# Attention scores by 64-row matmuls on unpadded keys, and another order for the last two attention tiles

## The chip, the cores and the metric

The kernel runs on the eight cores of one Trainium2 chip. Each core works on its own half of one prompt stream and on one of eight sample streams; no core waits for another. The metric is the device time of the slowest core in microseconds (us).

## The reference

Two layers over a residual stream of 1024 channels. Layer A is a recurrent block (short convolution, gated linear recurrence, output projection). Layer B, where the change lies, is attention with 16 query heads of 64 channels over 2 key/value heads, in windows of 128 keys and the own chunk, with a learned sink per head and a distance penalty (ALiBi):

```python
q, gate = b_queries(x, b_norm, b_w_in, q_norm)      # rms-normed projection, 16 heads x 64
s = q . k - slope_h * |distance|                     # per head; 8 query heads share one key head
p = exp(s - m) / (sum exp(s - m) + exp(sink_h - m))
o = p @ v
x = x + (o * silu(gate)) @ b_w_out                   # 1024 x 1024
```

The prompt streams attend over two chunks before their own; a sample stream has 16 new rows, which attend over 128 cached keys and their own 16.

## The kernel before

**Tiles.** A core has 18 tiles of layer B of 128 rows (numbers 0 to 17, `NV = 18`). Tile 0 gives only keys and values, tiles 1 to 16 are prompt rows, and tile 17 is the sample tile: 16 real rows, padded to 128. Keys sit in a ring of four slots `K2`; the cached keys of the sample stream are in `K2C`.

**Layer A** runs first, as steps 0 to 105 of one software pipeline over blocks of 384 columns. The first three iterations of layer B are laced into its last steps, with a `prologue` at step 89 on ScalarE and GpSimd. GpSimd's prologue writes zeros to `KD` and `KDC` and ones to `VA` and `VAC`.

**Layer B** is an iteration `i` that each engine walks in its own written order; semaphores tie them together. Iteration `i` works on three tiles at once: projections of tile `f = i` ("front"), attention of tile `a = i - 2`, and the output projection of tile `o = i - 3`. Iterations 3 to 20 are run alone, after layer A. Iteration 18 has no front, 19 is attention for the sample tile and output projection for tile 16, 20 only the output projection of the sample tile.

In an iteration attention goes in four steps `st` of four heads:
- TensorE `scores(st)`: 8 matmuls, keys by queries, into the 1024 columns of `PS`. The keys are stored twice and padded with zeros to 128 rows, once for even and once for odd heads, since two heads lie on top of each other in the transposed queries `QNT`. So each matmul is 128 rows x 128 columns.
- ScalarE `expo(st)` (line 616): exp of all 1024 columns into `PX` (named PE in the trace).
- GpSimd (line 1014): times the table `EAB` of the penalty into `PTT`.
- TensorE `values(st)` (lines 415, 417): 8 matmuls of 65 columns into `PV`.
- VectorE `attn(st)`: sink, reciprocal, scaling (line 842), times gate `SGB` into `OG` (line 845).

The other work of an iteration, in the order of each engine:
- TensorE: `scores(0)`, both halves of the query projection, `scores(1)`, keys and values of the front, `values(0)`, `scores(2)`, `out_proj(0)`, `out_proj(1)` (line 430), `values(1)`, `scores(3)`, gate projection first half, `values(2)`, second half, `values(3)`.
- ScalarE: `expo(0)`, three passes for the gate (625 to 627), squares (630), `expo(1)`, squares of the keys, `ssb` (591, it waits for the load of tile `f + 2`), `expo(2)`, root of the norms (596, 597), `normb` (600), `expo(3)`.
- VectorE: gate times projection (853), `attn(0)`, sums of squares (863), values (872), `resid(0)` (849), `attn(1)`, `resid(1)`, queries (796), `attn(2)`, keys (802, 812), `attn(3)`.
- SyncE issues the transfers: transpose of `OG` into `OGT` (303), load of tile `f + 2` (288), transpose of keys (318), of queries (324), of the next inputs (295), store of the result (336).

`out_proj` writes `P1`, which the gate projection uses too: it waits until the gate of tile `o + 2` is taken up (`s_sgb`), and the next user of `P1` waits for `resid`.

Of the kernel before, what the change touches and what calls it, by code (L numbers as in the profile page):

```python
# [13 lines left out]
NCH = 8  # L14
# [33 lines left out]
def build(seq=SEQ):  # L48
# [51 lines left out]
    EAB = sb("EAB", [128, 2, N_HEADS, 128], BF16)  # L100
# [39 lines left out]
    K2 = sb("K2", [128, NAH, 2, 2, 128], BF16); VA = sb("VA", [128, NAH, 2, 65], BF16)  # L140
    K2C = sb("K2C", [128, 2, 2, 128], BF16); VAC = sb("VAC", [128, 2, 65], BF16)
    KN = sb("KN", [128, 128])
    KOUT = sb("KOUT", [128, 128]); VOUT = sb("VOUT", [128, 128])
    KD = sb("KD", [128, 2, 2, 128], BF16)
# [3 lines left out]
    KDC = XCb[:, :, :].rearrange("p a b -> p (a b)")[:, 0:512]  # L148
# [34 lines left out]
    s_eab, s_kdz, s_vaz, s_kdc = sem("s_eab"), sem("s_kdz"), sem("s_vaz"), sem("s_kdc")  # L183
# [10 lines left out]
    s_sc, s_exp, s_pt, s_pvm, s_den, s_og = sem("s_sc"), sem("s_exp"), sem("s_pt"), sem("s_pvm"), sem("s_den"), sem("s_og")  # L194
    s_wob, s_y = sem("s_wob"), sem("s_y")
# [22 lines left out]
    def sp():  # L218
# [78 lines left out]
        def iteration(i):  # L297
            f, o = i, i - 3
            if 1 <= o < NV:
# [11 lines left out]
            if f == 5:  # L311
                e.wait_ge(s_kdc, 1)
                e.dma_start_transpose(out=K2C[:, :, :, :].rearrange("p k r t -> p (k r) t"), in_=KDC).then_inc(s_k2c, 16)
            if 0 <= g < NV:
# [3 lines left out]
                e.dma_start_transpose(out=K2[:, g % NAH].rearrange("p k r t -> p (k r) t"),  # L318
# [57 lines left out]
    def pe():  # L376
# [4 lines left out]
        def iteration(i):  # L381
# [6 lines left out]
            def scores(st):  # L388
# [14 lines left out]
                ins.then_inc(s_sc, 1)  # L403

            def values(st):
# [8 lines left out]
                for jj in range(4):  # L414
                    e.matmul(PV[:, jj * 65:(jj + 1) * 65], PTT[st % 2][:, jj * 128:(jj + 1) * 128], VAp[:, kvh, :],
                             start=True, stop=False)
                    ins = e.matmul(PV[:, jj * 65:(jj + 1) * 65], PTT[st % 2][:, 512 + jj * 128:512 + (jj + 1) * 128],
# [15 lines left out]

            if att:
                scores(0)
# [751 lines left out]
```

## Time and profile before

| | us |
|---|---|
| median of 3 runs | 870.33 (868.75 to 870.37) |
| profiled execution, its own time | 872.8 |
| its span, first to last instruction, slowest core (5) | 871.7 |
| spans of the eight cores | 852.6 to 871.7 |
| layer A and the laced iterations | up to about 571 |
| iterations 3 to 17 | about 571 to 825 |
| iterations 18 to 20 | about 825 to 871.7 |

In the profile PE is TensorE's matmul, PEld its weight load, DVE VectorE, ACT ScalarE, POOL GpSimd, SP or SPq SyncE's queue. Over the span PE is busy 71%, DVE 71%, ACT 62%, POOL 60%. L followed by a number is a line of the kernel. PEclk is TensorE's granted clock as a share of 2.4 GHz.

### The profile page before, as it was taken

How to read it: one execution, taken by the hardware profiler on the slowest of the kernel's cores; microseconds unless marked ns; L12 is line 12 of the kernel's file. 1: busy time of each engine (PE TensorE's matmuls, PEld its weight loads, DVE VectorE, ACT ScalarE, POOL GpSimd, SP SyncE). 2: the span in 40 equal slices, each digit the busy share in tenths (PEclk: the TensorE clock that was granted, in tenths of full speed). 3: DMA queues.
4: the chain of work that ended last, by engine and by line, in shares of the span. 5: the costliest groups of instructions: out<-in, count | busy, mean ns of one | idle time of the engine just before them, and what ended most of it. 6: DMA issues, size and time to landing. Idle time of an engine off the chain costs nothing.

```text
span 871.7 us, 13678 instructions; the slowest of 8 cores (852.6 to 871.7 us)
## 1 busy us (share of the span) xinstructions
PE 619.3 (71%) x3777; PEld 325.5 (37%) x3777; DVE 616.7 (71%) x1090; ACT 543.6 (62%) x820; POOL 522.7 (60%) x523
## 2 busy tenths in 40 slices
PE   0336476256476777989798966869898888989765
PEld 0112233023133434545454532335554454545432
DVE  3225778387878897989888964448788687688743
ACT  4435886287785977777777672356775766765530
POOL 1214878568878798878787873244454455445451
PEclk9856877687877997999999999889999999999977
DMA  8767844814235151526252424784555665563221
GB/s 157 136 75 181 166 112 98 155 54 129 86 95 126 33 157 49 158 98 154 87 135 102 122 83 129 135 193 92 138 105 127 126 112 127 109 128 91 62 67 40
DMA packets 128912, 98.74 MB, mean 113 GB/s; under 512 B 102479, under 2 KB 110567, under 8 KB 128839
## 3 DMA queue, kind: packets, MB, share of 16 engines
q1 hardware_dynamic: 119223, 87.91, 41.8%
q0 software_dynamic: 9616, 9.96, 8.1%
q8 instruction: 33, 0.54, 0.3%
q14 instruction: 40, 0.33, 0.2%
HBM read 64.67 MB, written 18.19 MB: 95 GB/s over the span
## 4 chain that ended last, share of the span: by engine, by line
issue 22%; PE 21%; POOL 18%; ACT 15%; DMA 12%; DVE 10%; SPq 1%; POOLq 0%; DVEq 0%; ACTq 0%
POOL TI L1024 5%; PE PW L547 5%; POOL A L1031 4%; DMA XNT<-XNK 4%; PE P L423 3%; PE XP L503 3%; DMA WG<-wgx 3%; PE P L430 3%; PE PG L533 3%; ACT PE L616 2%; POOL XCb L1042 2%; ACT A L700 2%; DMA OGT<-OG 2%; POOL HG L1054 2%; DVE SS L863 2%
## 5 line engine op out<-in xcount | busy, mean ns | idle before, releaser
L1014 POOL TENSOR_TENSOR PTT<-PE,EAB 128x1024 bf16<-128x1024 f32 x68 | 145.1, 2135 | 144.5 <-ACT PE L616 144.5
L503 PE MATMUL XP<-XNT,WinX 128*128 128x387 bf16 (+1 forms) x704 | 156.2, 376 | 41.6 <-DMA XNT<-XNK 40.3
L907 DVE SCALAR_TENSOR_TENSOR TI<-XP,PVT,TI 128x384 f32<-128x384 f32 (+1 forms) x264 | 154.2, 592 | 9.2 <-ACT TI L665 8.0
L1042 POOL CAST XCb<-TI 128x384 bf16<-128x384 f32 (+1 forms) x88 | 75.6, 859 | 109.6 <-DVE TI L907 109.5
L516 PE MATMUL GR<-XCb,WG 128*128 128x384 bf16 (+1 forms) x176 | 50.0, 371 | 126.5 <-POOL XCb L1042 77.7
L423 PE MATMUL P<-WinB,XNT 128*128 128x512 bf16 x544 | 129.6, 388 | 11.8 <-DVE QN L796 6.6
L616 ACT ACTIVATE PE<-PS,MNEG 128x1024 f32<-128x1024 f32 x68 | 75.2, 1105 | 92.0 <-PE PS L401 92.0
L936 DVE TENSOR_TENSOR_SCAN TI<-LA,HC,TI 128x384 f32<-128x384 f32 (+1 forms) x88 | 118.4, 1346 | 3.5 <-POOL TI L1024 3.5
L503 PEld LDWEIGHTS XP<-XNT,WinX 128*128 128x128 bf16 x704 | 78.4, 112 | 111.8 <-issue 78.5
L1024 POOL TENSOR_TENSOR TI<-A,TI 128x384 f32<-128x384 f32 (+1 forms) x88 | 105.3, 1197 | 22.8 <-ACT A L700 22.7
L665 ACT ACTIVATE TI<-XP,PVT 128x384 f32<-128x384 f32 (+1 forms) x88 | 58.2, 661 | 84.8 <-PE XP L503 73.7
L947 DVE SCALAR_TENSOR_TENSOR TI<-GI,TI 128x384 f32<-128x384 f32 (+1 forms) x88 | 47.6, 540 | 73.4 <-ACT GI L673 73.2
L1031 POOL TENSOR_TENSOR A<-LA 128x384 f32<-128x384 f32 (+1 forms) x88 | 84.1, 956 | 0.0
L671 ACT ACTIVATE GR<-GR,BAH 128x384 f32<-128x384 f32 (+1 forms) x88 | 48.0, 545 | 54.0 <-PE GR L516 53.5
L533 PE MATMUL PG<-XNT,WinG 128*128 128x384 bf16 (+1 forms) x384 | 75.2, 343 | 6.6 <-DVE SG L914 6.3
L423 PEld LDWEIGHTS P<-WinB,XNT 128*128 128x128 bf16 x544 | 51.6, 99 | 69.7 <-issue 19.0
L547 PE MATMUL PW<-WoutA,HG 128*128 128x512 bf16 (+1 forms) x288 | 68.0, 379 | 8.6 <-DVE XR L962 7.1
L845 DVE TENSOR_TENSOR OG<-TMPO,SGB 128x256 bf16<-128x256 f32 x68 | 70.4, 1035 | 2.3
L516 PEld LDWEIGHTS GR<-XCb,WG 128*128 128x128 bf16 x176 | 14.4, 102 | 153.3 <-issue 150.0
L430 PE MATMUL P<-WoutB,OGT 128*128 128x512 bf16 x272 | 67.5, 406 | 4.9 <-DMA OGT<-OG 4.9
L401 PE MATMUL PS<-QNT,K 128*128 128x128 bf16 x528 | 41.8, 223 | 28.7 <-ACT PE L616 27.8
L677 ACT ACTIVATE LA<-GR,CH 128x384 f32<-128x384 f32 (+1 forms) x88 | 58.7, 667 | 0.0
(126 smaller groups left out, 1080.9 us busy)
## 6 DMA issues: line engine op xcount, KB each, us to landing
XS<-xt SPq DMA_DIRECT2D x32, 512.0 KB, 3.9
x1d<-XR SPq DMA_DIRECT2D x18, 512.0 KB, 3.2
XR<-xt SPq DMA_DIRECT2D x17, 512.0 KB, 3.4
BST<-w_in_b SPq DMA_DIRECT2D x16, 512.0 KB, 4.6
XS<-x1d SPq DMA_DIRECT2D x9, 512.0 KB, 5.2
X<-x1d SPq DMA_DIRECT2D x9, 512.0 KB, 5.2
yp<-XS SPq DMA_DIRECT2D x8, 512.0 KB, 2.8
yp<-X SPq DMA_DIRECT2D x8, 512.0 KB, 2.9
```

The lines of the kernel that those rows point to most:

```text
L423: ins = e.matmul(P[:, half * 512:(half + 1) * 512], X1T[f % 3][:, kc, :], WinB[:, kc, c0 + half * 512:c0 + (half + 1) * 512], start=(kc == ...
L430: ins = e.matmul(P1[:, half * 512:(half + 1) * 512], v3(OGT)[:, kc, :], WoutB[:, kc, half * 512:(half + 1) * 512], start=(kc == 0), stop=( ...
L503: ins = e.matmul(XP[s % NXP][:, 0:n + 3], WinX[:, kc, c * 128:(c + 1) * 128], XNT[k % 2][:, kc, X0 - 3:X0 + n], start=(kc == 0), stop=(kc ...
L533: ins = e.matmul(PG[j % 2][:, 0:n], WinG[:, kc, cj * 128:(cj + 1) * 128], XNT[kj % 2][:, kc, X0:X0 + n], start=(kc == 0), stop=(kc == NCH ...
L547: ins = e.matmul(PW[0:n, :], HG[:, (8 * (kt - FULL0) + kc) % NHG, off:off + n], WoutA[:, kc, f * 512:(f + 1) * 512], start=(kc == 0), stop ...
L616: e.activation(PX[st % 2][:, :], PS[:, :], AF.Exp, bias=MNEG[:, 0:1])._wait_ge(s_sc, g + 1).then_inc(s_exp, 1)
L907: e.scalar_tensor_tensor(TI[:, g % NTI, 0:n], XP[g % NXP][:, t:t + n], PVT[:, 8 * t + cg:8 * t + cg + 1], TI[:, g % NTI, 0:n], ALU.mult, A ...
L936: ins = e.tensor_tensor_scan(t[:, 0:n], l[:, 0:n], t[:, 0:n], HC[:, cj:cj + 1], ALU.mult, ALU.add)
L1014: e.tensor_tensor(PTT[st % 2][:, :].rearrange("p (b j q) -> p b j q", b=2, j=4), PX[st % 2][:, :].rearrange("p (b j q) -> p b j q", b=2, j=4),
L1024: e.tensor_tensor(TI[:, j % NTI, 0:n], A2[:, j % NA2, 0:n], TI[:, j % NTI, 0:n], ALU.mult)._wait_ge(s_ti, j + 1).then_inc(s_b, 1)
L1031: e.tensor_tensor(A2[:, j % NA2, 0:n], LA[:, j % NLA, 0:n], LA[:, j % NLA, 0:n], ALU.mult)._wait_ge(s_ea, j + 1).then_inc(s_a2, 1)
L1042: e.tensor_copy(XCb[:, g % NXC, 0:n], TI[:, g % NTI, 0:n])._wait_ge(s_cv, 3 * g + 3).then_inc(s_xcb, 1)
```

## The change

Four edits belong together for the scores:

1. The keys are no longer padded. `KD`, `K2`, `K2C` and `KDC` are half as large: both copies of a key head (for even and odd heads) lie in one 128-row block, 64 rows each. The DMA transposes of the keys move half as many columns.
2. `scores(st)` uses 64 rows: even heads take rows 0 to 63, odd heads rows 64 to 127. The columns of `PS` are reordered so that even heads write its first bank and odd heads its second, and the two follow each other in turn.
3. `EAB` is laid out in the same new order, so GpSimd's multiply reads it in one run; `values(st)` picks its columns from the new places.
4. The zeroing of `KD` and `KDC` in GpSimd's prologue is gone, and with it the wait for layer A's last matmul of that kind (`s_i`).

And for the end:

5. Iteration 18: ScalarE does `expo(1)` before the gate's passes, and TensorE runs `scores(0)`, `scores(1)`, `values(0)`, `scores(2)`, `out_proj(0)`, `values(1)`, `scores(3)`, `out_proj(1)`, `values(2)`, `values(3)`. VectorE runs `attn(0)`, gate, `attn(1)`, `resid(0)`, `attn(2)`, `resid(1)`, `attn(3)`.
6. Iteration 19: the sample tile is done with 16 columns in place of 128, all 16 heads in one pass: 32 matmuls of 16 columns, one exp of 512 columns, four multiplies of 128 columns on GpSimd, 2 x 16 matmuls of 65 columns with 16 output rows, and two rounds of four VectorE operations on 16 rows. Its results are transposed in two halves. Only after that comes tile 16's output projection.
7. Iteration 20: the output projection of the sample tile with 16 rows, its 8 matmuls of the first half of the heads ahead of the 8 of the second.

```diff
-                for bank, Kt in ((0, K2p), (1, K2c)):
+                for kind, Kt in ((0, K2p), (1, K2c)):
                     for jj in range(4):
-                        oc, par = (h0 + jj) // 2, (h0 + jj) % 2
-                        ins = e.matmul(PS[:, bank * 512 + jj * 128:bank * 512 + (jj + 1) * 128], Kt[:, kvh, par, :],
-                                       v3(QNT[a % 3])[:, oc, :], start=True, stop=True)
+                        oc, par = (h0 + jj) // 2, jj % 2
+                        col = par * 512 + kind * 256 + (jj // 2) * 128
+                        ins = e.matmul(PS[:, col:col + 128], Kt[64 * par:64 * par + 64, kvh, :],
+                                       v3(QNT[a % 3])[64 * par:64 * par + 64, oc, :], start=True, stop=True)
                 ins.then_inc(s_sc, 1)
+            def sample_scores(h):
+                ...
+                for kind, Kt in ((0, K2p), (1, K2c)):
+                    for jj in range(8):
+                        oc, par = 4 * h + jj // 2, jj % 2
+                        col = par * 512 + h * 128 + kind * 64 + (jj // 2) * NS
+                        ins = e.matmul(PS[:, col:col + NS], Kt[64 * par:64 * par + 64, h, :],
+                                       v3(QNT[a % 3])[64 * par:64 * par + 64, oc, 0:NS], start=True, stop=True)
+            def sample_values(h):
+                P = (P0, PS)[h]
+                ...
+                for jj in range(8):
+                    c0 = (jj // 4) * 512 + (jj % 4) * 65
+                    col = (jj % 2) * 128 + (jj // 2) * NS
+                    e.matmul(P[0:NS, c0:c0 + 65], PTT[h][:, col:col + NS], VAp[:, h, :], start=True, stop=False)
+                    ins = e.matmul(P[0:NS, c0:c0 + 65], PTT[h][:, col + 64:col + 64 + NS], VAc[:, h, :],
+                                   start=False, stop=True)
+            def sample_out():
+                for g in range(2):
+                    e.wait_ge(s_ogs[g], 16)
+                    if g == 0:
+                        e.wait_ge(s_y, 2 * (NV - 2))
+                    for half in range(2):
+                        for kc in range(4 * g, 4 * g + 4):
+                            ins = e.matmul(P1[0:NS, half * 512:(half + 1) * 512], OGTS[:, kc, :],
+                                           WoutB[:, kc, half * 512:(half + 1) * 512], start=(kc == 0), stop=(kc == NCH - 1))
+                        if g == 1:
+                            ins.then_inc(s_wob, 1)
+            if i == NV:
+                scores(0)
+                scores(1)
+                values(0)
+                scores(2)
+                e.wait_ge(s_ogt, 16 * o)
+                e.wait_ge(s_sgb, min(o + 2, NV - 1))
+                out_proj(0)
+                values(1)
+                scores(3)
+                out_proj(1)
+                values(2)
+                values(3)
+                return
+            if i == NV + 1:
+                sample_scores(0)
+                sample_scores(1)
+                sample_values(0)
+                sample_values(1)
+                e.wait_ge(s_ogt, 16 * o)
+                e.wait_ge(s_y, 2 * (o - 1))
+                out_proj(0)
+                out_proj(1)
+                return
```

SyncE, transposes of the sample tile and of the keys; GpSimd, prologue and sample tile:

```diff
+            if i == NV + 1:
+                for h in range(2):
+                    e.wait_ge(s_og, 4 * (NV - 2) + h + 1)
+                    e.dma_start_transpose(out=OGTS[:, 4 * h:4 * h + 4, :],
+                                          in_=QN[0:NS, 512 * h:512 * h + 512]).then_inc(s_ogs[h], 16)
-                e.dma_start_transpose(out=K2[:, g % NAH].rearrange("p k r t -> p (k r) t"),
+                e.dma_start_transpose(out=K2[:, g % NAH],
                                       in_=KD[:, :, :, :].rearrange("p k r t -> p (k r t)")).then_inc(s_k2t[g % NAH], 16)
...
-            e.memset(KD[:, :, :, :].rearrange("p k r t -> p (k r t)"), 0.0).then_inc(s_kdz, 1)
-            e.wait_ge(s_i, NG)
-            e.memset(KDC, 0.0).then_inc(s_kdz, 1)
...
+            if a == NV - 1:
+                ...
+                for h in range(2):
+                    e.wait_ge(s_pvm, 4 * b - 1 + h)
+                    e.wait_ge(s_exp, 4 * b + 1)
+                    for z in range(2):
+                        ins = e.tensor_tensor(half(PTT[h][:, 0:256], z), half(PX[0][:, 256 * h:256 * h + 256], z),
+                                              EAB[:, 2 * h + z, :, :, :, 0:NS].rearrange("p r k j q -> p (r k) j q"), ALU.mult)
+                    ins.then_inc(s_pt, 1)
```

## Rows read from the trace of the kernel before

**Rows 1.** Busy time by stretch, core 5: window, busy by engine, PEclk, DMA share, GB/s

```profile
707.60:724.10 16.50, 14.71 (x121) 8.31 (x120) 12.88 (x26) 11.04 (x14) 8.52 (x4) 1.00 0.65 121
...
860.00:871.70 11.70, 6.00 (x16) 2.10 (x16) 1.38 (x2) 0.00 (x0) 0.00 (x0) 0.65 0.15 28
```

**Rows 2.** Chain that ended last: start, us, what; eleven such pieces

```profile
616.61 1.35 DVE SS L863
...
783.38 1.34 DVE SS L863
```

**Rows 3.** Timeline of one iteration, core 5: start, us, engine, line, what

```profile
707.66 0.61 PE L401 MATMUL PS<-QNT,K 128*128 128x128 bf16 x8
...
714.59 2.12 POOL L1014 TENSOR_TENSOR PTT<-PE,EAB 128x1024 bf16<-128x1024 f32 x1 [2.97 <-ACT PE L616]
714.63 2.37 DVE L845 TENSOR_TENSOR OG<-TMPO,SGB 128x256 bf16<-128x256 f32 x1
...
721.35 2.13 POOL L1014 TENSOR_TENSOR PTT<-PE,EAB 128x1024 bf16<-128x1024 f32 x1 [0.50 <-ACT PE L616]
```

**Rows 4.** The same iteration: the load of a later tile and who waits

```profile
711.07 0.43 SPq L288 DMA_DIRECT2D XS<-x1d  x1
...
716.49 1.06 ACT L591 ACTIVATE XNK<-XS 128x1024 bf16<-128x1024 f32 x1 [1.80 <-DMA XS<-x1d]
```

**Rows 5.** Timeline of one iteration on core 3

```profile
696.27 1.06 ACT L591 ACTIVATE XNK<-XS 128x1024 bf16<-128x1024 f32 x1 [0.23 <-DMA XS<-x1d]
...
701.29 0.42 DVE L845 TENSOR_TENSOR OG<-TMPO,SGB 128x256 bf16<-128x256 f32 x1
...
702.70 2.12 POOL L1014 TENSOR_TENSOR PTT<-PE,EAB 128x1024 bf16<-128x1024 f32 x1 [2.07 <-ACT PE L616]
```

**Rows 6.** Timeline at the end of layer A, GpSimd's prologue

```profile
508.66 0.52 POOL L1001 MEMSET KD<- 128x512 bf16 x1
...
511.08 1.00 DVE L936 TENSOR_TENSOR_SCAN TI<-LA,HC,TI 128x256 f32<-128x256 f32 x1 [0.65 <-POOL TI L1024]
```

**Rows 7.** TensorE's short matmuls: line 401 (ns min/median/max), and seven in a row

```profile
L401 PE MATMUL PS<-QNT,K x528: 216/219/314, 571.0 to 853.7; 128*128 128x128 bf16 x176
...
718.56 0.19 PE L415 MATMUL PV<-VA,PTT 128*128 128x65 bf16 x1
...
718.74 0.19 PE L415 MATMUL PV<-VA,PTT 128*128 128x65 bf16 x1
```

**Rows 8.** Timeline of iteration 18: first scores, gate, last gated result

```profile
825.15 0.61 PE L401 MATMUL PS<-QNT,K 128*128 128x128 bf16 x8 [0.19 <-issue]
...
830.13 1.22 DVE L853 TENSOR_TENSOR SGB<-SGB,P 128x1024 f32<-128x1024 f32 x1 [3.05 <-ACT SGB L627]
...
843.85 0.42 DVE L845 TENSOR_TENSOR OG<-TMPO,SGB 128x256 bf16<-128x256 f32 x1
```

**Rows 9.** Chain that ended last, from 825 on

```profile
832.26 5.92 PE P L430 x16
...
848.67 4.55 PE P L430 x16
...
859.63 3.09 DMA OGT<-OG
...
862.96 6.02 PE P L430 x16
869.01 0.69 DVE X L849
```

**Rows 10.** Groups by line and shape: busy, mean ns; idle before

```profile
L1024 POOL TENSOR_TENSOR TI<-A,TI 128x288 f32<-128x288 f32 x8 | 7.2, 898 | 5.8 <-ACT A L700 5.8
...
L962 DVE TENSOR_TENSOR XR<-XR,PW 16x512 f32<-16x512 f32 x2 | 1.4, 676 | 4.1 <-PE PW L547 4.1
...
L616 ACT ACTIVATE PE<-PS,MNEG 128x1024 f32<-128x1024 f32 x68 | 75.2, 1105 | 92.0 <-PE PS L401 92.0
```

**Rows 11.** Issue to landing of the transposed keys, over all iterations

```profile
DMA to landing us min/median/max: 2.4/5.4/6.9
```

More of the change, by code:

```diff
@@ L194, in build @@
     s_sc, s_exp, s_pt, s_pvm, s_den, s_og = sem("s_sc"), sem("s_exp"), sem("s_pt"), sem("s_pvm"), sem("s_den"), sem("s_og")
+    s_ogs = [sem("s_ogs%d" % i) for i in range(2)]
     s_wob, s_y = sem("s_wob"), sem("s_y")
@@ L298, in iteration @@
             f, o = i, i - 3
-            if 1 <= o < NV:
+            if 1 <= o < NV - 1:
                 e.wait_ge(s_og, 4 * o)
@@ L312, in iteration @@
                 e.wait_ge(s_kdc, 1)
-                e.dma_start_transpose(out=K2C[:, :, :, :].rearrange("p k r t -> p (k r) t"), in_=KDC).then_inc(s_k2c, 16)
+                e.dma_start_transpose(out=K2C[:, :, :], in_=KDC).then_inc(s_k2c, 16)
             if 0 <= g < NV:
@@ L432, in out_proj @@
                 ins.then_inc(s_wob, 1)
+            if i == NV:
[22 more added lines that the diff above has]
+                return
+            if i == NV + 2:
+                sample_out()
+                return
             if att:
@@ L617, in expo @@
                              bias=MNEG[:, 0:1])._wait_ge(s_sc, g + 1).then_inc(s_exp, 1)
+            if a == NV - 1:
+                e.wait_ge(s_pt, 4 * b)
+                e.activation(PX[0][:, 0:512].rearrange("p (h r x) -> p r h x", h=2, r=2),
+                             PS[:, :].rearrange("p (r u) -> p r u", r=2)[:, :, 0:256].rearrange("p r (h x) -> p r h x", h=2),
+                             AF.Exp, bias=MNEG[:, 0:1])._wait_ge(s_sc, 4 * b + 1).then_inc(s_exp, 1)
+                return
             if att:
                 expo(0)
+            if i == NV:
+                expo(1)
             if 1 <= p < NV:
@@ L630, in iteration @@
                 e.activation(SQ[:, 0:D], P0[:, :], AF.Square)._wait_ge(s_q, f).then_inc(s_qsq, 1)
-            if att:
+            if att and i < NV:
                 expo(1)
@@ new lines, in gate_b @@
+            def gate_b():
+                e.tensor_tensor(SGB[p % 3][:, :], SGB[p % 3][:, :], P1[:, :], ALU.mult)._wait_ge(s_sig, p).then_inc(s_sgb, 1)
+            def resid(h):
+                n = NS if o == NV - 1 else 128
+                e.tensor_tensor(X1[o % NX1][:n, h * 512:(h + 1) * 512], X1[o % NX1][:n, h * 512:(h + 1) * 512],
+                                P1[:n, h * 512:(h + 1) * 512], ALU.add)._wait_ge(s_wob, 2 * (o - 1) + h + 1).then_inc(s_y, 1)
+            if i == NV:
+                attn(0)
+                gate_b()
+                attn(1)
+                resid(0)
+                attn(2)
+                resid(1)
+                attn(3)
+                return
@@ L852, in iteration @@
+            if i == NV + 1:
+                sample_attn(0)
+                sample_attn(1)
+                resid(0)
+                resid(1)
+                return
             if 1 <= p < NV:
-                e.tensor_tensor(SGB[p % 3][:, :], SGB[p % 3][:, :], P1[:, :], ALU.mult)._wait_ge(s_sig, p).then_inc(s_sgb, 1)
+                gate_b()
             if att:
@@ L1008, in iteration @@
             a = i - 2
-            if 1 <= a < NV:
+            if a == NV - 1:
+                b = a - 1
+                half = lambda T, z: T.rearrange("p (m z j q) -> p m z j q", m=4, z=2, j=2)[:, :, z]
+                for h in range(2):
[5 more added lines that the diff above has]
+                    ins.then_inc(s_pt, 1)
+            elif 1 <= a < NV:
                 for st in range(4):
```

68 lines of the change are left out of this document (48 added, 20 removed).

## The prediction

> **What bounds the kernel now.** I read the busy times by stretch first, then the chain that ended last, then the timeline of single iterations. Of the 871.7 us, about 254 are iterations 3 to 17 and 46.5 the last three. In a plain iteration no engine is full: in 16.5 us TensorE is busy 14.7, VectorE 12.9, ScalarE 11.0 and GpSimd 8.5, at a granted clock of 1.00 [rows 1]. So a loop of waits sets the pace. The chain passes line 863 eleven times, from 616.61 to 783.38 us: ten periods of 16.68 us on average [rows 2]. A change is worth only what it takes out of the loop that closes last.
>
> There are two such loops, nearly equal, and the chain shows only one of them, since it follows semaphores and not the wait of VectorE behind GpSimd. That wait is seen in line 845: it takes 0.42 us alone but 2.37 us when it starts just after a multiply of GpSimd (714.63 against 714.59), and ends when that ends [rows 3, 5].
>
> Loop A: `scores(0)` (0.61) - `expo(0)` - three gate passes - squares - `expo(1)` - GpSimd's second multiply (2.12), which holds VectorE's line 845 - sums of squares - norms - `normb` - `expo(3)` - GpSimd's fourth multiply, 721.35 to 723.48 - `values(3)` - `scores(0)` of the next tile [rows 3]. Every piece starts when the one before ends.
>
> Loop B has no score matmul in it: last gated result - transpose and load issued, 711.07 - load lands, ScalarE starts line 591 at 716.49 after 1.80 us of idling on it - `expo(2)` - GpSimd's third multiply, which holds line 845 of `attn(1)` - `resid(1)` - VectorE's queries, keys, `attn(3)` [rows 4]. The load takes 5.4 us from issue here. On core 3 in another iteration it came in time (idle 0.23 us), line 845 of `attn(1)` took 0.42 us, and still GpSimd's fourth multiply sat idle 2.07 us for `expo(3)` [rows 5]: there loop A alone set the pace. On core 5, the slowest, both close within some tenths of a us.
>
> At the end another thing rules. Iterations 18 to 20 have no projections that fill TensorE: the clock falls (mean 0.65 of 2.4 GHz in the last stretch [rows 1]), and three output projections of 16 matmuls stand in the chain with 5.92, 4.55 and 6.02 us, one of them for 16 rows of which the other 112 are padding [rows 9].
>
> **The change part by part**, against the profiled execution: 872.8 us with a span of 871.7, 2.5 us above the median of 870.33.
>
> *Prologue.* Two memsets of 0.52 us go; they start 0.46 us apart, so 0.92 us of GpSimd [rows 6]. VectorE's scan after them waited 0.65 us for GpSimd. The rest of the time VectorE would still be busy with what stands before. Bounds 0 and -0.9; I take **-0.5**, near the wait seen.
>
> *Scores, duration.* A group is 8 matmuls in 0.61 us, each 0.219 from start to end, so they start 0.056 apart [rows 3, 7]. No row shows 64-row matmuls. From below: if an even and an odd one run side by side, the pitch is that of short matmuls. Seven matmuls of 65 columns start within 0.18 us, 0.030 apart, each with its own weight load [rows 7]; 7 x 0.030 + 0.219 = 0.43, so -0.18 a group. From above: if they don't overlap, 0. If TensorE must also empty between the two kinds, one matmul's time in flight beyond its pitch, 0.219 - 0.056 = 0.16 us, is paid twice a group: +0.32. I take -0.18.
>
> A rule of the Trainium skill speaks against this edit: "Changing tiling mode (not just tile) drains the TensorE" ("TensorEngine Tiling (Array Packing)", Key Properties). By it each of the 68 groups would pay two such emptyings; the sum with them is the second rival.
>
> *Scores, worth.* Only `scores(0)` lies in loop A. `scores(1)` runs beside the gate passes; `scores(2)` and `scores(3)` stand on TensorE ahead of `resid(0)` and `values(1)`, which end within 0.1 us of VectorE's own path, so there a gain is hidden and a loss would show. Loop B gives nothing, so core 5 gets the 0.18 only where its load is quick. Bounds for the 13 iterations 3 to 15: 0 and 13 x -0.18 = -2.3; I take half, **-1.2**. Iterations 16 and 17 have no load; in 16 loop A alone counts (-0.2), in 17 `scores(2)` and `scores(3)` too, as the last multiply waits for them (-0.5): **-0.7**.
>
> *Smaller key transposes.* From issue to landing they take 2.4 us alone and up to 6.9 behind the load [rows 11]. Half the columns saves part of it. It lands 6 us before its tile's scores want it, and it is issued after the load. Taken at **0**; below it lies the third rival.
>
> *Contiguous table.* GpSimd's multiply is 2.12 us for 1024 columns [rows 3]; the same elements are read. 0.
>
> *Iteration 18*, by durations of rows, from `scores(0)` at 825.15 [rows 8]. `expo(0)` 825.6 to 826.7, `scores(1)`, `expo(1)` 827.3 to 828.4 (1.1 each [rows 10]). Three gate passes, 3.3 us, to 831.7; VectorE's gate 1.22, to 833.1 (before: 830.13 to 831.35 [rows 8]). So the added order makes the gate later, and `out_proj(0)`, which waits for it, starts at 833.25, not 832.1. It runs at the low clock, 8 x 0.427 (512 columns at 1.2 GHz) = 3.4, to 836.7. `values(1)` and `scores(3)` to 837.9, no longer behind `out_proj(1)`; `expo(3)` to 839.0; multiply 2.13, to 841.2; `values(3)` to 842.0 while VectorE does `attn(2)` and `resid(1)`; `attn(3)` to 843.6. Before it ended at 844.27 [rows 8]. **-0.7.**
>
> *Iteration 19.* Before, attention of the sample tile took until 859.5: four full steps with an output projection of 4.55 us in their midst [rows 9]. Now: 32 matmuls of 16 columns, 0.030 apart at the high clock and twice that at the low one: 1.0 to 1.9, I take 1.3, to 843.3. Exp of 512 columns 0.7, to 844.1. GpSimd: 898 ns for 288 columns and 2120 for 1024 [rows 3, 10] make 1.66 ns a column and 0.42 fixed, so 0.63 each; they overlap a little, two in 1.1 us, to 845.2. `sample_values(0)` with its wait 1.3, to 846.5. Four VectorE operations 0.15, 0.18, 0.68, 0.68 (512 columns on 16 rows took 676 ns [rows 10]; rows save nothing) and gaps, 1.8, to 848.3; the second half to 850.1. Transposes are issued then and land after 2.4 [rows 11], the second at 852.6.
> Meanwhile tile 16's transpose is issued at 843.7 and lands after 3.1 [rows 9], 846.8. Its output projection starts after `sample_values(1)`, 847.5, and takes 5.3 between 4.55 and 6.02 [rows 9]: 852.8. `resid(1)` to 853.6.
>
> *Iteration 20.* `sample_out` needs the transposes (852.6) and `resid(1)` (853.6). 16 matmuls of 512 columns at the high clock, since TensorE was just busy for 5 us: 16 x 0.213 + 0.17 = 3.6, to 857.3; at the low clock up to 6.0 [rows 9]. Residual 0.69, to 858.0, and the store with issue 2.0 (before: 869.70 to 871.7). End at **860.0**, so the three iterations give **-11.7**. Bounds: clock high throughout -14, low in `sample_out` and double price of GpSimd's small pieces -8.
>
> Where the stalls go: the 5 us of idle TensorE ahead of the last projection [rows 9] are filled by tile 16's projection, and the last wait is now `resid(1)` of tile 16, 1.0 us later than the second transpose.
>
> Sum: -0.5 - 1.2 - 0.7 - 11.7 = **-14.1**; 872.8 - 14.1 = 858.7 for an execution like the profiled one, and 870.33 - 14.1 = **856** for the median.
>
> **The rivals.**
> 1. *The end gives only half.* `sample_out` and the small steps run at the low clock: +2.4 for the projection, +1 for scores and values, +1.2 for GpSimd's pieces. 856.2 + 4.6 = 861. For it: 0.65 of clock in the last stretch [rows 1]. Against: that stretch began with 5 us of idling, the new one does not.
> 2. *TensorE empties at each change of kind, or the pairs don't overlap.* Before `scores(0)` the emptying is already covered: the last short matmul ends as it begins. `scores(2)` and `scores(3)` lose 0.14 net each; +0.3 an iteration over 15, and the -1.9 of the scores are lost: 856.2 + 6 = 862. For it: the rule above; against: no row.
> 3. *The load gets quicker.* If the key transposes share the DMA engines with the load instead of following it, half of them gone gives loop B up to 0.4 us in each of 12 iterations, and loop A's -0.18 counts in full: 856.2 - 4.8 - 1.1 = 850. For it: the load takes 5.4 us [rows 4]. Against: the keys always land after it.
> 4. *Slower.* One mechanism: a change of kind costs more than a whole matmul's time. At 0.45 us a change, 0.9 - 0.18 in each of `scores(2)`, `scores(3)` and `scores(0)` gives some 1.1 to 2 us in each of 15 iterations, 870.3 - 12.2 + 17 = 875. It decides from about 0.35 us a change. TensorE has 1.8 us of room in 16.5 [rows 1], so the first of it would vanish there.
>
> **How the numbers follow.** Forecast 0.55, rival 1 0.16, rival 2 0.16, rival 3 0.10, rival 4 0.03. Predicted 856. Range 849.5 to 863: rival 3 below, rivals 1 and 2 above. A change within 0.2% (1.7 us) can't be told from none here. Faster 0.96, same 0.01, slower 0.03.
>
> **What the new profile would show.** Line of the scores: a group in 0.43 us, the next kind of matmul right behind. Periods of line 863 at 16.5 to 16.6. Last `attn(3)` of tile 16 some 18.5 us after iteration 18's first scores, end at 35 us after them (before 46.5). `sample_out` 3.6 us, waiting for `resid(1)`. Wrong would be: gaps of 0.1 to 0.2 us around each score group, a period over 16.9, or the last projection waiting for its second transpose.

## The result and the profile after

| | before | after |
|---|---|---|
| median of the runs | 870.15 us (868.75 to 870.37, 4 runs) | 855.46 us (854.17 to 862.52, 4 runs) |
| ratio | | 0.9854, 95% interval 0.9816 to 0.9892 |
| profiled execution, slowest core | 872.8 us, span 871.7 (core 5) | 854.9 us, span 853.8 (core 2) |

Predicted were 856 us and a range of 849.5 to 863. The gain is 14.7 us, forecast 14.1.

Cores differ by up to 20 us within one execution, so I cut each core's trace at two marks and take means over the eight: the first exponential of iteration 3, and the last sums of squares (iteration 17). The second profile of each kernel is from the experiments below.

| stage, mean of 8 cores, us | before, two profiles | after, two profiles | forecast change |
|---|---|---|---|
| start to the exponential of iteration 3 | 562.5, 560.3 | 556.6, 556.5 | -0.5 |
| from there to the sums of squares of iteration 17 | 244.5, 245.6 | 242.5, 243.1 | -1.9 |
| from there to the end | 55.2, 55.3 | 45.6, 45.4 | -11.7 |

So the middle came about as forecast, the end gave 9.7 instead of 11.7, and the start gave 4 to 6 instead of half a microsecond. The mean core gained about 17 us by these stages, more than the 14.7 of the slowest core's median.

A score group in the timeline of core 2, TensorE (answers to [rows 3, 7]):

```profile
717.48 0.40 PE L410 MATMUL PS<-QNT,K 64*128 64x128 bf16 x8
717.81 3.63 PE L474 MATMUL P<-WinB,XNT 128*128 128x512 bf16 x16
721.37 0.40 PE L410 MATMUL PS<-QNT,K 64*128 64x128 bf16 x8
721.70 1.05 PE L532 MATMUL PM<-Wkv,XNT 128*128 128x256 bf16 x8
```

Read the starts, not only the durations. A score matmul still takes 0.216 us from start to end, so eight in 0.40 start (0.40 - 0.216) / 7 = 0.026 apart: even and odd heads run side by side. But eight at 0.026 are 0.21 us, and the key projection starts 0.33 after the first score: 0.12 is lost there. Ahead of the group, 16 projection matmuls of 0.216 would be done at 721.27, and the score starts at 721.37: 0.10 more. Before, the next kind came 0.45 after the first score (719.02 to 719.47 on the same core), which is 8 x 0.056, with no gap. TensorE's time for a group is thus about 0.43 us against 0.45: only the result comes sooner, by 0.2.

The chain of core 2 runs from the sums of squares of iteration 4 to those of iteration 16, 12 periods in 199.13 us, 16.6 each (answer to [rows 2]):

```profile
593.23 1.34 DVE SS L985
...
792.36 1.34 DVE SS L985
```

Busy time by stretch, core 2: one late iteration, and the last 11.7 us (answer to [rows 1]):

```profile
709.63:726.54 16.91, 14.83 (x122) 7.55 (x121) 13.45 (x27) 11.21 (x15) 8.62 (x4) 1.00 0.55 118
842.10:853.80 11.70, 8.05 (x31) 2.88 (x29) 4.17 (x7) 0.00 (x0) 0.00 (x0) 0.89 0.16 54
```

The granted clock of the last stretch is 0.89 where it was 0.65. The turn from iteration 17 to 18, timeline of core 2 (answer to [rows 8]):

```profile
817.08 0.40 PE L410 MATMUL PS<-QNT,K 64*128 64x128 bf16 x8
...
818.71 4.39 POOL L1143 TENSOR_TENSOR PTT<-PE,EAB 128x1024 bf16<-128x1024 f32 x2 [4.97 <-ACT PE L694]
818.73 2.38 DVE L928 TENSOR_TENSOR OG<-TMPO,SGB 128x256 bf16<-128x256 f32 x1
...
821.24 1.24 SPq L306 DMA_TRANSPOSE OGT<-OG  x1
...
824.65 0.16 DVE L922 TENSOR_TENSOR SMO<-PV,SINKE 128x4 f32<-128x4 f32 x1 [3.54 <-DMA OGT<-OG]
...
828.26 3.27 PE L481 MATMUL P<-WoutB,OGT 128*128 128x512 bf16 x8 [5.94 <-DVE SGB L952]
```

These rows show a collision that I hadn't forecast: the last gated result of tile 15 (line 928) starts 0.02 us after GpSimd's first multiply and takes 2.38 us instead of 0.42. SyncE can issue the transpose of `OG` only then, `attn(0)` waits 3.54 us for it, and gate and projection come behind that. This happened on all 8 cores of the second profile and on 6 of 8 of the first, at the turn to iteration 17 or 18, and on none in the two profiles of before. Only the turn to iteration 18 lies in the end stage: there it stood on 5 cores of the first profile and on 7 of the second.

The sample tile and the end, timeline of core 2 (answer to [rows 9]):

```profile
836.75 0.69 ACT L699 ACTIVATE PE<-PS,MNEG 128x512 f32<-128x512 f32 x1 [3.49 <-PE PS L424]
837.12 0.42 DVE L928 TENSOR_TENSOR OG<-TMPO,SGB 128x256 bf16<-128x256 f32 x1
837.58 1.57 POOL L1135 TENSOR_TENSOR PTT<-PE,EAB 128x128 bf16<-128x128 f32 x4 [2.12 <-ACT PE L699]
...
841.18 5.36 PE L481 MATMUL P<-WoutB,OGT 128*128 128x512 bf16 x16 [0.51 <-DMA OGT<-OG]
...
846.57 0.69 DVE L956 TENSOR_TENSOR X<-X,P 128x512 f32<-128x512 f32 x1 [1.09 <-PE P L481]
...
847.41 3.61 PE L450 MATMUL P<-WoutB,XNK 128*16 128x512 bf16 x16 [0.87 <-DVE X L956]
...
851.06 0.68 DVE L956 TENSOR_TENSOR X<-X,P 16x512 f32<-16x512 f32 x1 [0.19 <-PE P L450]
851.81 0.34 SPq L344 DMA_DIRECT2D ys<-X  x1
```

Four full steps of the sample tile have become one exponential of 0.69 us and four small multiplies of 1.57 together, and tile 16's projection fills what was idle time. As forecast, the last projection takes 3.6 us and waits for `resid(1)` (0.87).

### The profile page after: what moved, and what is told of

Read it like the earlier page. It is cut to its first block, busy times and chain, and to the rows that moved or that the text cites. A ratio compares the mean times of both kernels' runs of the same rounds, so it can differ in the third digit from the quotient of the medians.

```text
span 853.8 us, 13649 instructions; the slowest of 8 cores (836.0 to 853.8 us)
## 1 busy us (share of the span) xinstructions
PE 605.1 (71%) x3777; PEld 306.6 (36%) x3777; DVE 612.9 (72%) x1082; ACT 539.7 (63%) x817; POOL 515.5 (60%) x521
## 4 chain that ended last, share of the span: by engine, by line
issue 22%; PE 19%; POOL 18%; ACT 15%; DMA 13%; DVE 11%; SPq 2%; POOLq 0%; DVEq 0%; ACTq 0%
POOL TI L1152 5%; PE PW L625 4%; POOL A L1159 4%; PE P L474 4%; DMA XNT<-XNK 3%; DMA X<-x1d 3%; DMA WG<-wgx 3%; PE PG L611 3%; PE XP L581 3%; DMA OGT<-OG 2%; ACT A L786 2%; DMA GAIN<-anorm 2%; POOL HG L1182 2%; POOL XCb L1170 2%; DVE SS L985 2%
## 5 line engine op out<-in xcount | busy, mean ns | idle before, releaser
L1143 POOL TENSOR_TENSOR PTT<-PE,EAB 128x1024 bf16<-128x1024 f32 x64 | 137.4, 2149 | 136.3 <-ACT PE L694 136.3
L581 PE MATMUL XP<-XNT,WinX 128*128 128x387 bf16 (+1 forms) x704 | 151.6, 367 | 40.8 <-DMA XNT<-XNK 38.7
L694 ACT ACTIVATE PE<-PS,MNEG 128x1024 f32<-128x1024 f32 x64 | 70.6, 1104 | 79.0 <-PE PS L410 79.0
L581 PEld LDWEIGHTS XP<-XNT,WinX 128*128 128x128 bf16 x704 | 76.6, 110 | 108.0 <-issue 72.2
L928 DVE TENSOR_TENSOR OG<-TMPO,SGB 128x256 bf16<-128x256 f32 x64 | 66.7, 1042 | 2.2
L481 PE MATMUL P<-WoutB,OGT 128*128 128x512 bf16 x256 | 61.3, 394 | 6.6 <-DVE SGB L952 5.9
L1182 POOL TENSOR_TENSOR HG<-TI,SG 128x384 bf16<-128x384 f32 (+1 forms) x48 | 46.6, 971 | 15.1 <-PE PW L625 9.8
```

The costliest lines, as they stand in the source:

```text
L581: ins = e.matmul(XP[s % NXP][:, 0:n + 3], WinX[:, kc, c * 128:(c + 1) * 128], XNT[k % 2][:, kc, X0 - 3:X0 + n], start=(kc == 0), stop=(kc ...
L694: e.activation(PX[st % 2][:, :], PS[:, :], AF.Exp, bias=MNEG[:, 0:1])._wait_ge(s_sc, g + 1).then_inc(s_exp, 1)
L928: e.tensor_tensor(OG[:, st * 256:(st + 1) * 256], T_[:, :], SGB[a % 3][:, st * 256:(st + 1) * 256], ALU.mult)._wait_ge(s_den, 3 * g + 3).t ...
L1143: e.tensor_tensor(PTT[st % 2][:, :], PX[st % 2][:, :], EAB[:, st, :, :, :, :].rearrange("p r k j q -> p (r k j q)"), ALU.mult)._wait_ge(s_ ...
```

## The experiments

All stages are means over eight cores of one profile. Two kernels with the same instructions in the same order differ by up to 2.5 us in the middle and 1.8 in the end, so a single mean carries about 1 us; where it matters I average kernels. "Late gated result" means the 2.4 us of line 928 at the turn to iteration 17 or 18.

| kernel | ratio to before, 95% | first | middle | end | cores with the late gated result |
|---|---|---|---|---|---|
| before, again | 1.0003 (0.9971 to 1.0035) | 560.3 | 245.6 | 55.3 | 0 |
| changed, again | 0.9827 (0.9787 to 0.9867) | 556.5 | 243.1 | 45.4 | 8 |
| keys padded | 0.9821 (0.9773 to 0.9868) | 556.1 | 243.9 | 43.2 | 0 |
| pairs apart | 0.9875 (0.9816 to 0.9934) | 554.5 | 244.7 | 46.8 | 7 |
| pairs apart, two lines | one run, 856.3 us | 558.4 | 242.2 | 45.0 | 6 |
| one row group | one run, 860.2 us | 558.6 | 245.5 | 41.8 | 0 |
| old end | 0.9955 (0.9915 to 0.9996) | 557.3 | 242.5 | 55.7 | 8 |
| old order of iteration 18 | 0.9815 (0.9770 to 0.9860) | 556.6 | 243.7 | 44.6 | 8 |
| zeroing kept | 0.9873 (0.9846 to 0.9900) | 557.4 | 243.5 | 45.4 | 8 |
| GpSimd after `attn(3)` | 0.9829 (0.9800 to 0.9857) | 555.9 | 243.2 | 44.2 | 0 |
| that, and the sample's sum in other banks | 0.9802 (0.9780 to 0.9824) | 557.3 | 242.6 | 42.6 | 0 |
| the same with padded keys | 0.9825 (0.9785 to 0.9865) | 560.3 | 245.1 | 42.4 | 0 |

### Keys padded again

The edit, shortened:

```diff
-Kt[64 * par:64 * par + 64, kvh, :], v3(QNT[a % 3])[64 * par:64 * par + 64, oc, :]
+Kt[:, kvh, par, :], v3(QNT[a % 3])[:, oc, :]
+e.memset(KD, 0.0); e.wait_ge(s_i, NG); e.memset(KDC, 0.0)
```

> The changed kernel with the keys padded to 128 rows again (four matrices of 128 x 128 a tile, the zeroed tables, 128-row score matmuls), and everything else, the layout of the scores and the new end too, as changed. Theory of the prediction: a group of eight scores takes 0.61 us again and not 0.40, its latency stands on the loop, so the stretch from the first exponential of iteration 3 to the last sum of squares of iteration 17 grows by 2.0 us (242.5 to about 244.5), the end by 0.4 (three groups and the sample's), the total to 858.0. Rival (TensorE empties at each change between 64-row and 128-row matmuls, so the halves give nothing): the stage stays at 242.5 and the total at 855.5; in its trace the next kind then starts right after a group, at 0.44 to 0.46 us from the first score, where it is 0.33 in the changed kernel. Both say that the group's neighbours start without an extra gap here.

The group took 0.61 us again with the next kind at 0.45, and the middle grew by 0.8 to 1.4. But the end, expected 0.4 longer, shrank by 2.3, and the total is the changed kernel's. The turn to iteration 18, timeline of core 1, shows most of the reason:

```profile
814.79 0.42 DVE L931 TENSOR_TENSOR OG<-TMPO,SGB 128x256 bf16<-128x256 f32 x1
814.98 4.31 POOL L1149 TENSOR_TENSOR PTT<-PE,EAB 128x1024 bf16<-128x1024 f32 x2 [5.18 <-ACT PE L694]
815.04 0.61 PE L410 MATMUL PS<-QNT,K 128*128 128x128 bf16 x8 [1.30 <-ACT PE L694]
815.35 2.03 SPq L306 DMA_TRANSPOSE OGT<-OG  x1
```

VectorE now starts 0.19 us ahead of GpSimd; in the changed kernel it is 0.02 behind. The difference is the 0.2 us by which the quicker scores let GpSimd start sooner. What they win in the middle, they lose at this turn. By means over the cores, `attn(3)` of tile 16 ends 18.8 us after iteration 18's first scores here and 20.3 in the changed kernel (both profiles). The other 0.8 us are in tile 16's output projection, 4.4 against 5.2 us. It runs partly at the low clock, for a part that differs from core to core: 4.1 us at a granted clock of 0.88 on one core of the changed kernel's second profile, 6.3 at 0.56 on another.

The cores say the same without another kernel. Five profiles share the changed end and its scores (changed twice, zeroing kept, pairs apart twice). In them the end takes 46.2 us on the 30 cores with the late result at the turn to iteration 18, and 43.9 on the 10 without.

### Pairs apart, and apart on two lines

The edit of the second kernel, shortened. The first has the same order of matmuls in one loop, on one line:

```diff
-for kind, Kt in ((0, K2p), (1, K2c)):
-    for jj in range(4):
+for kind, Kt, jj in ((0, K2p, 0), (0, K2p, 2), (1, K2c, 0), (1, K2c, 2)):
+    ins = e.matmul(PS[:, col:col + 128], Kt[0:64, kvh, :], v3(QNT[a % 3])[0:64, (h0 + jj) // 2, :], ...)
+for kind, Kt, jj in ((0, K2p, 1), (0, K2p, 3), (1, K2c, 1), (1, K2c, 3)):
+    ins = e.matmul(PS[:, col:col + 128], Kt[64:128, kvh, :], v3(QNT[a % 3])[64:128, (h0 + jj) // 2, :], ...)
```

> The changed kernel with the eight 64-row matmuls of a score group ordered as four of the upper rows and then four of the lower ones, instead of in turn. Theory of the prediction (two row groups work at the same time only when they alternate): the pitch goes from 0.026 back to 0.05 to 0.06 us, the group from 0.40 to 0.60, the stage of iterations 3 to 17 grows by about 2.0 us, the total goes to 857.5 to 858. Rival (it is the half height itself, not the overlap, that is quicker): pitch 0.026, 855.5, no change. Second rival (alternating is not needed, the queue reaches past a matmul that waits for its rows): pitch between the two, 855.5 to 856.5.

> The kernel with the pairs apart, the same order of the eight score matmuls, but written as two loops, so that the four of the upper rows and the four of the lower rows have a line each and their starts can be told apart. All eight in one row group take 0.61 us, in turn 0.40, apart 0.41. Theory A (each row group takes its matmuls when its rows are free, ahead of program order): the first lower one starts within 0.03 us of the first upper one, and each line has its four within some 0.17 us at a pitch of 0.056. Theory B (matmuls start strictly in program order): the four lower ones start after the four upper ones; then, with 0.056 between those of the same rows, the group takes at least 0.55 us, which the 0.41 seen before speaks against, unless the pitch within a line is 0.026.

The group stayed at 0.41: my theory that they must alternate fell. With a line for each half, the timeline of TensorE (core 2) tells how:

```profile
714.93 0.21 PE L408 MATMUL PS<-QNT,K 64*128 64x128 bf16 x1
714.94 0.23 PE L412 MATMUL PS<-QNT,K 64*128 64x128 bf16 x1
714.98 0.21 PE L408 MATMUL PS<-QNT,K 64*128 64x128 bf16 x1
715.01 0.22 PE L412 MATMUL PS<-QNT,K 64*128 64x128 bf16 x1
```

The program has four of line 408 and then four of line 412. The first of line 412 is fifth in the program, and it starts 0.01 us after the first. This is so in all 431 groups on the eight cores between 575 and 800 us that have all eight records (0.013 to 0.016 us). The middle of 244.7 in the one and 242.2 in the other, with the same instructions, is the spread named above.

### All in one row group

```diff
-Kt[64 * par:64 * par + 64, kvh, :], v3(QNT[a % 3])[64 * par:64 * par + 64, oc, :]
+Kt[0:64, kvh, :], v3(QNT[a % 3])[0:64, oc, :]
```

The odd heads take the even heads' keys and queries here, so their scores are left out.

> The changed kernel with all eight score matmuls of a group in the upper 64 rows: the odd heads take the even heads' keys and queries, so their scores are left out. In the kernel with the pairs apart the group still took 0.41 us (pitch 0.026), so alternating isn't needed. Theory A (the two row groups have work of their own and run side by side even as four and four): with one row group the pitch goes to 0.056 and the group to 0.61, as with 128 rows. Theory B (a matmul of 64 rows is itself twice as quick): 0.40 again.

```profile
721.82 0.62 PE L410 MATMUL PS<-QNT,K 64*128 64x128 bf16 x8
722.37 1.05 PE L532 MATMUL PM<-Wkv,XNT 128*128 128x256 bf16 x8
```

Half the height alone gives nothing: 0.056 a matmul, as with 128 rows. And the next kind starts 0.55 after the first score, 0.10 more than 8 x 0.056: the switch costs this without any overlap too. Its stages don't compare directly: the last sums of squares stand 7.4 us ahead of iteration 18's first scores here and 8.7 to 9.2 elsewhere, which puts about 1.5 us more into the middle (245.5) and less into the end (41.8). From those scores to the end it takes 34.3 us, the padded kernel 34.1. Over the nine profiles whose group takes 0.40 or 0.41 the middle is 243.1; over the four others with 0.61 (before twice, padded twice) it is 244.8. Measured up to iteration 18's first scores instead, it is 252.1 against 254.0. The quicker group is worth about 1.8 us there.

### The end, in parts

```diff
-            if i == NV:
-                scores(0)
...
-            if i == NV + 1:
-                sample_scores(0)
...
```

On every engine the branches for iterations 18 to 20 are gone in the first kernel, and those for iteration 18 alone in the second.

> Only the first part of the change: 64-row scores, no zeroing, the new table layout; iterations 18 to 20 in the order of before, and the sample tile with all 128 columns and four groups. The trace of the changed kernel puts 9.6 us of its gain behind the last sum of squares of iteration 17. If that is the new end, this kernel needs 55.2 us there less what four groups of quicker scores in each of two tiles give (0.2 each where they are on the path, 0.5 to 1.0): 54.5 us, total 864 to 865.5. If the stage before has drawn part of the 9.6 us forward (quicker scores let the last tiles come earlier), it is under 53 us there, total 862 to 863.

The end is 55.7, so no part of the gain was drawn forward: the new end gives 10.2 us (55.7 to 45.5) even with the collision, and the quicker scores give the end nothing while the collision stands (here at the turn to iteration 18 on 5 of 8 cores). My expectation of half a microsecond to one there was wrong.

> The changed kernel with iteration 18 in the order of before on TensorE, ScalarE and VectorE; the sample tile stays 16 columns in one pass. The prediction put 0.7 us on the new order of iteration 18 and 11.0 on the sample tile. By that: 856.2, 0.7 above the changed kernel. Rival (the new order costs rather than gives, since the last gating of tile 15 meets GpSimd's two first multiplies back to back, which lie 2.2 us each because the second exponential now comes early): here only one multiply stands ahead, the gated result's 2.4 us stay or go, and the time is 855.5 or below, 854 at the least.

It gives 44.6 against 45.5 and a ratio within the other's interval: forecast -0.7, measured nothing that these profiles can tell. The late gated result stands here as well, on all cores, with a single multiply ahead of it (core 2):

```profile
821.95 2.13 POOL L1118 TENSOR_TENSOR PTT<-PE,EAB 128x1024 bf16<-128x1024 f32 x1 [4.97 <-ACT PE L680]
821.97 2.39 DVE L912 TENSOR_TENSOR OG<-TMPO,SGB 128x256 bf16<-128x256 f32 x1
```

So it is not the new order that brings the collision, but the scores. Where it stands, the new order even makes it dearer: `attn(3)` of tile 16 ends 21.0 us after iteration 18's first scores with it (12 cores) and 19.8 with the old order (8 cores). Without the collision the new order has 18.0 (4 cores), before 18.5. No run has the old order with the turn mended, so what the new order alone is worth stays open.

### The zeroing kept

```diff
+e.memset(KD, 0.0).then_inc(s_kdz, 1); e.wait_ge(s_i, NG); e.memset(KDC, 0.0).then_inc(s_kdz, 1)
```

> The changed kernel with GpSimd's two zeroings (of half the width, since the tables are smaller) and their wait for the last input gate back, and VectorE's two waits for them. Prediction: 0.5 us of the gain is this part, so 856.0. The traces put the first exponential of iteration 3 at 562.5 us before and 556.6 after as a mean over the cores (571.6 and 565.5 at the latest). Rival (the wait held GpSimd in the layer A stage and the 6 us there are its removal): the first exponential of iteration 3 comes at about 562.5 again and the total is 860 to 861. Third: the 6 us are the spread between executions, and the total is 855.5, unchanged.

The first stage took 557.4 us, 0.8 more than in the changed kernel, and the ratio of 0.9873 beside 0.9854 and 0.9827 doesn't decide either. But the place itself can be read. VectorE makes 96 scans, those of layer A's recurrence, and from the 77th to the 82nd all fourteen profiles agree within 0.1 us (16.3 to 16.4). The 82nd and the 86th, in before (core 5), with the zeroing kept and in the changed kernel (core 2 each), with the wait between them where there is one; timelines:

```profile
509.19 0.22 DVE L938 TENSOR_TENSOR_SCAN TI<-LA,H0S,TI 128x16 f32<-128x16 f32 x1
517.86 0.22 DVE L938 TENSOR_TENSOR_SCAN TI<-LA,H0S,TI 128x16 f32<-128x16 f32 x1
...
505.03 0.22 DVE L1063 TENSOR_TENSOR_SCAN TI<-LA,H0S,TI 128x16 f32<-128x16 f32 x1
506.50 1.00 DVE L1061 TENSOR_TENSOR_SCAN TI<-LA,HC,TI 128x256 f32<-128x256 f32 x1 [0.21 <-POOL TI L1158]
513.27 0.22 DVE L1063 TENSOR_TENSOR_SCAN TI<-LA,H0S,TI 128x16 f32<-128x16 f32 x1
...
506.52 0.84 DVE L1060 TENSOR_TENSOR_SCAN TI<-LA,H0S,TI 128x16 f32<-128x16 f32 x1
513.50 0.22 DVE L1060 TENSOR_TENSOR_SCAN TI<-LA,H0S,TI 128x16 f32<-128x16 f32 x1
```

They lie 8.67, 8.24 and 6.98 us apart, and the cores of each kernel agree within 0.02. All four profiles with the zeroing at full width (before twice, padded twice) have 8.67, the one at half width 8.24, all nine without it 6.97 or 6.98. So the zeroing costs 1.7 us there, at half width 1.3. From the 82nd scan to the first exponential of iteration 3 the means over the cores are 60.4, 59.9 and 59.1: 1.3 us of the cost are left by then, at half width 0.8.

> The kernel before, unchanged, profiled once more. Its first profile has the first exponential of iteration 3 at a mean of 562.5 us over the cores, and six kernels with the change or parts of it have it at 554.5 to 557.4, among them two with the zeroings and their wait back. If the 6 us are the spread between executions, this profile has 554 to 560; if something of the change that all of them share (the layout of the table) shortens layer A, it has 561 to 564 again. From the first exponential of iteration 3 to the end it should show 299 to 301 us as before, 244 to 245 of it up to the last sum of squares of iteration 17.

The second profile of before has 560.3, between the ranges expected for chance (554 to 560) and for a cause (561 to 564). Most of the difference arises in the first 200 us, where the change does no more than lay out one table differently. By stretch, TensorE on cores 1 and 0 of the first profile of before (window, busy and count, clock, DMA share, GB/s):

```profile
0.00:100.00 100.00, 33.89 (x133) 0.80 0.73 131
100.00:200.00 100.00, 51.16 (x220) 0.78 0.58 125
...
0.00:100.00 100.00, 37.53 (x141) 0.78 0.75 141
100.00:200.00 100.00, 57.63 (x253) 0.85 0.55 135
```

The core with 353 matmuls done at 200 us reached iteration 3 at 568.6, that with 394 at 552.0. Over the 112 cores of all fourteen profiles a straight line through the counts (-0.35 us a matmul) leaves 1.4 us of scatter. Against this line the four profiles with the full zeroing lie 1.0 late and the nine without it 0.4 early, about the 1.3 us found at the scans.

The rest of the first stage's gain, about 3.4 us, lies ahead of the 82nd scan, which starts at 501.8 and 500.1 us in the profiles of before and at 497.5 and 497.6 in those of after. It goes with the counts: 372 matmuls on the mean core in the two profiles of before, 382 in the two of after. The two of before are the lowest of the fourteen (370 and 373, the others 377 to 389), the padded kernels, which have the zeroing and the wide keys but the new table, 387 and 377. So the table's layout may have a part in it; I didn't isolate that, and from core to core within one profile the counts differ by far more (346 to 407).

### Mending the turn

```diff
+if st == 0 and a >= NV - 3: e.wait_ge(s_og, 4 * (a - 1))     # GpSimd, ahead of its multiply
```

> The changed kernel with one more wait on GpSimd: its first multiply of iterations 17 and 18 waits for the last gated result of the tile before. Theory: in the changed kernel that result (line L928, 0.42 us alone) starts 20 ns behind GpSimd's two multiplies and takes 2.38 us, which puts the transpose of OG, the output projection and all behind them 2 us later; that is why the end gained 9.6 and not 11.7. By it the 2.38 us row falls to about 0.42, the multiply starts 0.5 us later, the end stage goes from 45.6 to 43.7 us and the total to 853.6. Rival (the path behind runs over the exponentials and values of tile 16, and the transpose is hidden): the row falls to 0.42 but the total stays at 855.5, or is 0.5 above for the later multiply.

Timeline of core 5, GpSimd, VectorE and the projections:

```profile
818.09 0.42 DVE L928 TENSOR_TENSOR OG<-TMPO,SGB 128x256 bf16<-128x256 f32 x1
...
818.64 1.22 SPq L306 DMA_TRANSPOSE OGT<-OG  x1
818.65 4.21 POOL L1145 TENSOR_TENSOR PTT<-PE,EAB 128x1024 bf16<-128x1024 f32 x2 [5.56 <-DVE OG L928]
...
828.54 0.61 PE L410 MATMUL PS<-QNT,K 64*128 64x128 bf16 x8
...
829.08 2.42 PE L481 MATMUL P<-WoutB,OGT 128*128 128x512 bf16 x8
```

The row fell to 0.42, the late result is gone from all cores, and the last gated result of tile 16 ends 18.5 us after iteration 18's first scores, the number forecast (20.5 in the changed kernel). The end went down by 1.3 (45.5 to 44.2), not 1.9. Up to `attn(3)` the mean core has the whole gain, 18.5 against 20.3 us after the first scores, although the second half of the projection takes 2.42 us here and the scores beside it 0.61 (1.90 and 0.40 at the high clock). The rest goes behind it: tile 16's projection takes 5.9 us against 5.2 on the mean core (core 5: 6.2 at a granted clock of 0.57; core 6: 4.3 at 0.84). The ratio alone would not have shown this gain.

### And the sample's sum in other banks

```diff
-e.matmul(P1[0:NS, half * 512:(half + 1) * 512], OGTS[:, kc, :], ...)      # after s_y, 2 * (NV - 2)
+e.matmul(P0[0:NS, half * 512:(half + 1) * 512], OGTS[:, kc, :], ...)      # no wait for resid(1)
```

> The last kernel, and the sample's output projection in the two banks that its first values used, instead of those that the last full tile's sum still reads. The sample's projection then need not wait for the second sum of tile 16 (0.87 us idle ahead of it in the changed kernel, behind a sum of 0.69). If the end is this chain, the total is 0.8 us below the kernel with the wait alone: 852.8. Rival: the transpose of the sample's second half, or the sum behind, sets the end, and nothing changes: 853.6.

The end fell to 42.6, by 1.6 where 0.8 was expected; 0.6 of it is tile 16's projection, 5.2 against 5.9 us. The two projections follow at once, chain of core 4:

```profile
837.52 5.76 PE P L479 x15
843.28 3.56 PE P L448 x16
846.87 0.67 DVE X L954
```

At 851.46 us (850.61 to 851.91) and a ratio of 0.9802 this is the fastest version measured. Beside the changed kernel (0.9854 and 0.9827) the intervals overlap; the layer B stages, 285.2 against 288.1 and 288.5, say 3 us.

> The changed kernel, unchanged, profiled and timed once more beside the others. By its first profile: 556 us to the first exponential of iteration 3, then 288 to the end, and the gated result of 2.4 us at the turn to iteration 18 on most cores. Total 855.5, ratio to before 0.983 to 0.986.

The stages and the late results came as expected; the ratio, 0.9827, is just below the 0.983 to 0.986 expected.

> The kernel with the wait on GpSimd and the sample's projection in the first values' banks, but with the keys padded and the 128-row scores of before. Theory (the quicker scores are worth 1.4 us in iterations 3 to 17 by the means over the cores, and without the collision nothing takes that back): 1.4 to 1.9 us slower than the same kernel with 64-row scores (851.5), so 853. Rival (TensorE is busy just as long, the latency gained is taken up by the waits for GpSimd, so 64 rows give nothing): 851.5, equal.

Middle 245.1 against 242.6, end equal, ratio 0.9825 against 0.9802. The sum of both stages is 2.3 us longer (287.5 against 285.2), the forecast 1.4 to 1.9. So once the turn is mended the 64-row scores seem to keep their 1.8 us; without it they give them back. This rests on one profile each, and the ratios alone don't separate the two.

## Why the prediction came out, point by point

- *Two loops, TensorE not full.* Held. The group's TensorE time stayed nearly the same (0.43 against 0.45), its latency fell by 0.2, and the middle lost about 1.8 us against -1.9 forecast. So it is latency that paid: with one row group TensorE needs 0.65 us a group, 0.2 more than before, and the time up to iteration 18's scores (252.9) is no longer than before's (253.7 and 254.8). That it paid in loop A alone no run isolates.
- *A score group 0.43 us.* It is 0.40 (pitch 0.026, not 0.030). That the pairs run side by side is shown; that they need to alternate is refuted.
- *Rival 2, emptying at a change of kind.* Its mechanism is there, at 0.10 to 0.12 us ahead of and behind a group, where I had feared 0.16 each; its price in time is not, since the quicker start of the result is worth more in loop A. The Trainium skill says "Changing tiling mode (not just tile) drains the TensorE" ("TensorEngine Tiling (Array Packing)", Key Properties), and the trace agrees with 0.1 us a change. I named gaps of 0.1 to 0.2 around each group as what would show the forecast wrong. They came and it wasn't: I had held the forecast of no gap and its worth for one thing.
- *Iterations 18 to 20, -11.7.* The term that was mis-sized, measured -9.7. The step that failed is iteration 18, "-0.7": `attn(3)` of tile 16 ended 20.5 us after the first scores on core 2, not 18.5. Over the cores it is 21.0 on the 12 with the late result at this turn and 18.0 on the 4 without. I had followed each engine's own waits into iteration 18, but not asked what GpSimd's first multiply, 0.2 us earlier, meets on VectorE, though [rows 3] show just this hold. The rule is in the Trainium skill too ("SBUF — State Buffer", SBUF: two separate sides): the pair of ports that the two share is an exclusive lock, and whichever starts first has it for the whole instruction. The trace agrees: 0.02 us behind cost 1.96 us, 0.19 ahead cost nothing. From `attn(3)` on, the working held: the last projection started 9.9 us behind it (forecast 10.0), 3.61 us long (3.6), waiting for `resid(1)`. On the mean core the way from `attn(3)` to the end went from 27.5 to 16.3 us, -11.2 where the two iterations were forecast at -11.0.
- *Inside it,* the sample's 32 score matmuls took about 0.6 us and not 1.3. Its exponential ended 1.4 us later than forecast, its last gated result 1.6: all that lies between held to 0.2.
- *Rival 1, half the end.* The clock of the last stretch was 0.89 and the last projection ran at the high level on 14 of 16 cores (3.6 us; 4.4 on the two others, at 0.81 on core 6), so it didn't come. Part of its mechanism showed in tile 16's projection, 4.1 to 6.3 us around the 5.3 taken, and in the second half of iteration 18's.
- *Prologue, -0.5.* The mechanism is there, but the term was mis-sized. Without the zeroing VectorE's scans come 1.7 us sooner, and 1.3 are left at iteration 3, outside my bounds of 0 and -0.9. I had counted only GpSimd's 0.92 us and VectorE's wait of 0.65, and not what stands behind them.
- *The first stage ahead of that* was taken at nothing. It gave about 3.4 us, which came in the first 200 us and whose cause is open. So the mark within 0.5 us was partly luck: a piece that I hadn't forecast stood in for the 2 us lost at the turn. The middle and the end, where nearly all of the forecast lay, account for about 12 us where 13.6 were forecast.
- *Rivals 3 and 4.* The load of a tile, from issue to landing, takes 5.1 to 5.2 us as before (5.2; the first profile of each), so rival 3 had nothing to start from; a change of kind costs 0.1 us and not 0.35.

## What to carry to other kernels

Ask of every operation that gets quicker what its successor now meets: 0.2 us on the scores moved GpSimd from just behind a VectorE instruction to just ahead of it, and cost 2 us in a place far from the edit. Where a step repeats at fixed distances, measure there: the scans showed 1.7 us within 0.02, where the mean of the stage couldn't tell 1 us. Packing two half-height matmuls side by side gains latency even if the switches eat the TensorE time, so it pays where the group stands in the loop and not where TensorE is full. When cores differ by 20 us, cut the trace at marks and compare stages.

## What the runs showed of the hardware

- Matmuls of the two row groups need not alternate: one that stood fifth in the program started 0.01 us after the first.
- A 64-row matmul of 128 columns is no quicker than a 128-row one (0.056 us from start to start); only a second row group is.
- A change between 64-row and 128-row matmuls cost 0.10 to 0.12 us each way.
- How far a core gets in its first 200 us (346 to 407 matmuls) sets its place at 550 us, with a spread of 20 us, in every kernel measured: 0.35 us for each matmul.
- Two memsets on GpSimd of 0.92 us together put VectorE's scans 1.7 us back; at half width (0.50 us) it was 1.3.
